# Rotary halves swapped by VectorE instead of a permutation matmul, sums of squares on VectorE alone, and the first four items interleaved, in a hybrid encoder layer

## The diff under test

- The features of q and k are stored in another order, set on the host by permuting the columns of `w_in` and the gains: 0 to 15, 32 to 47, 16 to 31, 48 to 127. The two rotary halves then begin at partitions 0 and 32. `pswap`, the matmul into `ppq` and its semaphore go; VectorE does two 32-partition products in place of one, each reading one group of 32 partitions and writing the other. The tables and POOL's two operations have 64 partitions.
- POOL no longer adds squares. VectorE adds both halves of a pair to `xacc`, each after the one before.
- TensorE does the first four items together, quarter by quarter (`pe_first_items`).
- `X_FROM[1]` goes from 0 to 2: squares of block 1 stand at items 2 to 5, its sum and root after item 6. SP loads block 1 once weight unit 1 has landed (before: unit 0).
- POOL does the reordering for head 0 ahead of its waits for the end of the projection. `q16` and `PT` change places in memory.

```diff
-X_FROM = {1: 0, 2: 8, 3: 16, ...
+X_FROM = {1: 2, 2: 8, 3: 16, ...
...
-            h.wait_ge(d_w[0], 16)
+            h.wait_ge(d_w[1], 16)
             sp_load_x(h, 1, 0)
...
-        def pool_x_sum(h, m):
...
-            h.tensor_tensor(out=t1[p][:], in0=ot[it.ot][0:32, :], in1=cosT[:, tsl], op=ALU.mult).then_inc(s_t1, 1)
+            h.tensor_tensor(out=t1[p][:], in0=ot[it.ot][0:64, :], in1=cosT[:, tsl], op=ALU.mult).then_inc(s_t1, 1)
...
-            for m in range(8):
-                pool_x_sum(h, m)
             loaded = 4
             for n in range(len(ITEMS) + 2):
-                if n in X_SQUARES:
-                    pool_x_sum(h, X_SQUARES[n])
-                    pool_x_sum(h, X_SQUARES[n] + 1)
                 if n == 12:
                     pool_load_unit(h, loaded)
...
-            h.wait_ge(s_acc, len(ITEMS))
...
+            h.wait_ge(s_fe, 8)
+            h.wait_ge(s_p0, 16)
             h.wait_ge(s_fq, 8)
             for hd in range(8 + 1):
+                if hd == 1:
+                    h.wait_ge(s_acc, len(ITEMS))
...
+        def pe_first_items(h):
+            h.wait_ge(d_w[0], 16)
+            h.wait_ge(d_w[1], 16)
+            for quarter in range(4):
+                h.wait_ge(s_h, quarter + 1)
+                for it in ITEMS[:NA]:
+                    for c in range(4 * quarter, 4 * quarter + 4):
+                        m = h.matmul(pacc[it.n][:].rearrange("p (u e) -> p u e", u=2),
+                                     lhsT=tokens(it)[:, c, 128 * it.tile:128 * it.tile + 128], rhs=wbf[:, 0:2, c, :],
+                                     start=c == 0, stop=c == 15)
...
-                    h.matmul(ppq[q % 2][:], lhsT=pswap[:], rhs=ot[it.ot][:], start=True, stop=True).then_inc(s_ppq, 1)
...
             if m >= 2:
...
+                h.wait_ge(s_xh, m - 1)
             h.activation(out=sqb[m % 2][:], in_=xq[n % NXQ][:, 2 * (m % 2):2 * (m % 2) + 2, :],
...
+            h.wait_ge(s_xh, m)
+            h.tensor_tensor(out=acc[:], in0=acc[:], in1=sq2[:, 0, :], op=ALU.add).then_inc(s_xa, 1)
+            h.wait_ge(s_xa, 7 * block + k)
+            h.tensor_tensor(out=acc[:], in0=acc[:], in1=sq2[:, 1, :], op=ALU.add).then_inc(s_xh, 1)
...
-                    h.tensor_tensor(out=t2[it.q % NS][:], in0=ppq[it.q % 2][0:32, :], in1=sinT[:, tsl],
+                    h.tensor_tensor(out=t2[it.q % NS][0:32, :], in0=ot[it.ot][32:64, :], in1=sinT[32:64, tsl], op=ALU.mult)
+                    h.tensor_tensor(out=t2[it.q % NS][32:64, :], in0=ot[it.ot][0:32, :], in1=sinT[0:32, tsl],
                                     op=ALU.mult).then_inc(s_t2, 1)
```

More of the change, by code:

```diff
@@ L780, in pe_x_sum @@
         def pe_x_sum(h, block):
-            h.wait_ge(s_xa, 7 * block + 7)
+            h.wait_ge(s_xh, 8 * block + 8)
             if block >= 2:
@@ L856, in pe_proj @@
             pe_x_sum(h, 0)
-            for n in range(len(ITEMS) + 2):
+            pe_first_items(h)
+            for n in range(NA, len(ITEMS) + 2):
                 if n < len(ITEMS):
@@ L940, in pe_program @@
         def pe_program(h):
-            h.wait_ge(d_c, 128)
+            h.wait_ge(d_c, 112)
             pe_proj(h)
@@ L1092, in dve_x_pair @@
             block, k = m // 8, m % 8
+            acc, sq2 = xacc[block % 2], sqb[m % 2]
             h.wait_ge(s_xs, m + 1)
-            if k == 0 and block >= 2:
-                h.wait_ge(s_sum, block - 1)
-            out = xacc[block % 2][:] if k == 0 else sqb[m % 2][:, 0, :]
-            h.tensor_tensor(out=out, in0=sqb[m % 2][:, 0, :], in1=sqb[m % 2][:, 1, :], op=ALU.add).then_inc(s_xh, 1)
+            if k == 0:
+                if block >= 2:
+                    h.wait_ge(s_sum, block - 1)
+                h.tensor_tensor(out=acc[:], in0=sq2[:, 0, :], in1=sq2[:, 1, :], op=ALU.add).then_inc(s_xh, 1)
+                return
+            h.wait_ge(s_xh, m)
+            h.tensor_tensor(out=acc[:], in0=acc[:], in1=sq2[:, 0, :], op=ALU.add).then_inc(s_xa, 1)
+            h.wait_ge(s_xa, 7 * block + k)
+            h.tensor_tensor(out=acc[:], in0=acc[:], in1=sq2[:, 1, :], op=ALU.add).then_inc(s_xh, 1)
         def dve_x_norm(h, block):
@@ L1353, in make_in_maps @@
     ones = np.ones((128, 128), dtype=np.float32).astype(BF)
[L1354 to L1358 removed]
+    order = np.r_[0:16, 32:48, 16:32, 48:128]
+    w_qk = w_in[0][:, :2048].reshape(DM, 16, 128)[:, :, order].reshape(DM, 2048)
+    w_all = np.concatenate([w_qk, w_in[0][:, 2048:]], axis=1)
     shared = dict(
         rms_g=np.ascontiguousarray(rms_gain[0].reshape(16, 128).T),
[L1361 to L1363 removed]
+        w_in=np.ascontiguousarray(w_all.reshape(16, 128, 24, 256).transpose(2, 1, 0, 3)).reshape(24, 128, 4096),
+        qg=np.ascontiguousarray(q_norm_gain[0].reshape(128)[order].reshape(128, 1)),
+        kg=np.ascontiguousarray(k_norm_gain[0].reshape(128)[order].reshape(128, 1)),
         w_f=np.ascontiguousarray(w_fourier[0]),
         w_out=np.ascontiguousarray(w_out[0]),
[L1366 removed]
+        ident=ident, ones=ones, onesf=np.ones((128, 128), dtype=np.float32),
     )
```

79 lines of the change are left out of this document (24 added, 55 removed).

## What the kernel has to compute

```
h = rmsnorm(x, rms_gain)                       # over the 2048 features
q, k, v, g_a, u_f, g_f = split(h @ w_in)       # 4 x 1024 columns, then 2 x 1024
q = rope(rmsnorm_128(q, q_norm_gain)); k = rope(rmsnorm_128(k, k_norm_gain))
# rope on features 0..31 of each head of 128:
#   x1, x2, rest = x[:16], x[16:32], x[32:]
#   out = concat(x1*cos - x2*sin, x1*sin + x2*cos, rest)
attn = mixture over (window, dilation) in (128,1), (512,4), (2048,16), times silu(g_a)
four = real(fft2(u_f per group of 256 channels)) @ w_fourier, times silu(g_f)
y = x + concat(attn, four) @ w_out
```

## Where the time went without the edit

| | |
|---|---|
| timed runs, median (lowest to highest) | 1574.01 us (1570.23 to 1574.72) |
| the profiled execution | 1566.48 us |
| its span on the slowest core (core 4) | 1564.6 us |
| spans of the cores 0 to 7 | 1562.5, 1547.6, 1564.2, 1546.3, 1564.6, 1545.8, 1562.6, 1550.2 us |
| TensorE, VectorE, ScalarE, POOL busy | 93%, 40%, 33%, 27% |
| projection, start to first attention matmul | 0 to 1047.5 us |

### One profiled run, no edit

How to read it: one execution, slowest core, us unless ns; L and a number is a source line. 1 busy time by engine, 2 the same in 40 slices (tenths; PEclk the granted TensorE clock), 3 DMA queues, 4 the chain that set the end, 5 groups by cost and what they waited for, 6 DMA issues and landing times.

```text
span 1564.6 us, 23659 instructions; the slowest of 8 cores (1545.8 to 1564.6 us)
## 1 busy us (share of the span) xinstructions
PE 1460.5 (93%) x7425; PEld 713.1 (46%) x7556; DVE 620.1 (40%) x816; ACT 520.3 (33%) x851; POOL 419.9 (27%) x313
## 2 busy tenths in 40 slices
PE   0999899989999999999999999988999899899999
PEld 0344344434444444444444455545666544344444
DVE  2663243252270333333320488815666625112211
ACT  2352342331452444444431222245777600000000
POOL 2231210220220666666660233303343210100000
PEclk9999999999999999999999999998999999999999
DMA  9676756234734223223336423269775495975554
GB/s 205 199 218 212 135 173 192 67 135 148 143 115 105 60 63 74 62 68 75 75 87 156 108 85 91 58 204 261 225 196 198 158 253 93 173 190 160 151 154 142
DMA packets 148500, 221.66 MB, mean 142 GB/s; under 512 B 10720, under 2 KB 112736, under 8 KB 137568
## 3 DMA queue, kind: packets, MB, share of 16 engines
q1 hardware_dynamic: 126224, 177.68, 36.3%
q0 software_dynamic: 22160, 42.47, 17.2%
HBM read 203.86 MB, written 58.72 MB: 168 GB/s over the span
## 4 chain that ended last, share of the span: by engine, by line
PE 73%; DMA 9%; DVE 5%; ACT 5%; issue 3%; POOL 3%; SPq 1%; ACTq 0%; DVEq 0%; POOLq 0%
PE ps_pacc L815 37%; PE ps_py L988 12%; PE ps_pacc L811 8%; PE ps_po L972 5%; DMA sb_xr<-x_own 3%; DMA sb_xq<-x_t 3%; DVE sb_sqb L1097 2%; POOL sb_xacc L683 2%; PE ps_pnum L936 2%; ACT sb_sqb L1004 2%; PE ps_psc L899 2%; PE ps_pden L938 2%; PE ps_psc L895 2%; DMA VR<-sb_ot 1%; DVE sb_hTb L1108 1%
## 5 line engine op out<-in xcount | busy, mean ns | idle before, releaser
L815 PE MATMUL ps_pacc<-sb_hTa,sb_wbf 128*128 128x512 bf16 x2505 | 562.3, 380 | 3.0 <-issue 0.2
L815 PEld LDWEIGHTS ps_pacc<-sb_hTa,sb_wbf 128*128 128x128 bf16 x2560 | 251.0, 98 | 304.5 <-issue 5.8
L815 PE MATMUL ps_pacc<-sb_hTb,sb_wbf 128*128 128x512 bf16 x753 | 169.3, 381 | 0.8
L683 POOL TENSOR_TENSOR sb_xacc<-sb_xacc,sb_sqb 128x512 f32<-128x512 f32 x70 | 88.6, 1265 | 172.7 <-DVE sb_sqb L1097 172.6
L696 POOL TENSOR_TENSOR sb_ot<-sb_t 32x512 bf16<-32x512 f32 x80 | 100.5, 1256 | 113.1 <-DVE sb_t L1191 112.7
L988 PE MATMUL ps_py<-sb_wo,sb_mixA 128*128 128x512 bf16 x503 | 120.7, 380 | 10.3 <-DVE sb_yo L1248 8.2
L1078 ACT ACTIVATE sb_PT<-ps_psc 128x512 bf16<-128x512 f32 x192 | 110.6, 596 | 46.9 <-PE ps_psc L899 46.9
L811 PE MATMUL ps_pacc<-sb_wbf,sb_hTa 128*128 128x512 bf16 x512 | 116.7, 391 | 6.8 <-DVE sb_hTa L1108 6.8
L988 PE MATMUL ps_py<-sb_wo,sb_mixF 128*128 128x512 bf16 x501 | 121.0, 382 | 0.5
L1248 DVE TENSOR_TENSOR sb_yo<-ps_py,sb_xr 128x512 f32<-128x512 f32 x64 | 44.3, 692 | 188.5 <-PE ps_py L988 123.0
L815 PEld LDWEIGHTS ps_pacc<-sb_hTb,sb_wbf 128*128 128x128 bf16 x768 | 75.6, 98 | 92.9 <-issue 3.4
(11 more groups left out here) (88 smaller groups left out, 1597.0 us busy)
## 6 DMA issues: line engine op xcount, KB each, us to landing
sb_xq<-x_t SPq DMA_DIRECT2D x40, 1024.0 KB, 11.0
sb_wbf<-w_in POOLq DMA_DIRECT2D x32, 1024.0 KB, 10.2
sb_xr<-x_own SPq DMA_DIRECT2D x64, 256.0 KB, 3.5
y<-sb_yo SPq DMA_DIRECT2D x64, 256.0 KB, 2.5
VR<-sb_ot SPq DMA_DIRECT2D x64, 128.0 KB, 4.4
KS<-sb_ot SPq DMA_DIRECT2D x64, 128.0 KB, 2.0
US<-sb_ug SPq DMA_DIRECT2D x64, 128.0 KB, 1.9
sb_kT<-KS SPq DMA_DIRECT2D x8, 1024.0 KB, 6.4
```

Source lines behind the costliest of these rows:

```text
L683: h.tensor_tensor(out=xacc[block % 2][:], in0=xacc[block % 2][:], in1=sqb[m % 2][:, 0, :], op=ALU.add).then_inc(s_xa, 1)
L815: m = h.matmul(pacc[a][:], lhsT=wbf[:, sl, c, 128 * it.sub:128 * it.sub + 128], rhs=src[:, c, :], start=c == 0, stop=c == 15)
```

## Forecast, written ahead of the run

TensorE, busy 93% of the span, was taken as the bound. Terms 17.3 - 2.5 + 8.7 - 5 + 0.5 = 19.0 us less gave 1547.5 for the profiled execution, 1555 us as timed median, range 1541 to 1570.

## Timing with the edit

New time over old: 0.987, so faster.

The changed kernel took **1554.9 us** (median of four runs; the kernel before beside them 1574.4), ratio 0.987 with an interval of 0.984 to 0.990. The forecast was 1555 with a range of 1541 to 1570. Medians in this document are over all executions of a kernel, while ratios leave out those in which the cores of one die ran slow, here one of 1717.9 us.

A forecast was written before the change was run, and what follows sets the result against it.

The forecast's parts named there:

- 1, the permutation: q/k stage: 80 permutation matmuls of 0.216 us leave TensorE, 17.3 us gained; items go from 3.89 to 3.67 us.
- Something else holding the item at 3.89: Rival, q/k stage: ScalarE and VectorE keep the cadence, so the gain is 1.7 us and the time 1572; chance 0.03.
- 2, the ring: q/k stage: POOL's two operations and VectorE's two halves exclude each other, 3.69 us an item against TensorE's 3.67; 2.5 us lost.
- The rival's 3.97: Rival, q/k stage: halves of 0.69 make the rotation ring set the pace, losing 19 us instead of 2.5: 1571.5; chance 0.14.
- roughly 5 us: q/k stage: an accumulator is handed back this long before TensorE wants it, absorbing the ring's lag of 2 to 7 us.
- the rival of 1676: Rival, q/k stage: crossing partition groups doubles a half to 1.38 us, ring 5.28 us, 124 us lost; chance 0.05.
- the 2.4 taken and the 11: Rotary tables of twice the bytes: first rotation 2.4 us later, absorbed; at the end, a load some 11 us late, 6 reaching TensorE.
- 3, sums of squares: Later blocks' waits: six small ones go, 5.8 us, blocks 4 and 7 gain 1.5 each; together 8.7 us gained.
- 4, the start: First matmul at 33 us, but the fifth weight load, issued earlier, delays x of block 1; 5 us lost.
- four items share each quarter: Start: 16 matmuls, 6.9 us at the low clock, against 2.7 us a normalized quarter, so waits for quarters end.
- Then the moved table number counts: Start: one item, not three, is left behind block 1's sum; item 8 follows normalization, ending at 83.4 instead of 80.7 us.
- 5, head 0: POOL's earlier reordering ends a 6.83 us wait, but TensorE then waits for the values of dilation 16; 0.5 us gained.

The follow-up runs named there:

- the second eviction: Changed kernel with VectorE's eviction of each q or k item done once more into a scratch buffer: 1553.7 us, ratio 0.9917 to the kernel before.
- one half twice: Changed kernel with VectorE's first half of each item's swap done once more into a scratch buffer: 1593.1 us, ratio 1.015 to the kernel before.
- second set: The changed kernel run again without edit, on another chip beside the kernel before: 1538.8 us, ratio 0.9831.
- Sums alone with the fifth unit held: Kernel before with sums of squares on VectorE alone and POOL's fifth weight load held behind x of block 1: 1553.1 us, ratio 0.9926.
- with the unit held: Changed kernel with POOL's fifth weight load held back by one wait, behind x of block 1: 1532.8 us, ratio 0.9794; repeated, 0.9818.
- first set: The changed kernel's original measurement, beside the kernel before: 1554.9 us, ratio 0.987.
- the kernel before, once more: The kernel before, run again without edit for a second trace: ratio 0.9996.
- The swap alone: Kernel before with only the new feature order, two VectorE halves and no permutation; POOL's sums, start and head 0 as before: 1545.4 us, ratio 0.9875.
- moving the copy back: Changed kernel with the fifth weight load held and POOL's reordering of q for head 0 at its old place: ratio 0.9827, against 0.9818 without that move.

## Looking back

### Why the prediction was right, and where it was wrong

**1, the permutation: right.** 307.4 to 289.9, 17.5 us for 17.3; items 3.67 us apart. Something else holding the item at 3.89 is refuted.

**2, the ring: the mechanism right, the term mis-sized.** Forecast 2.5 us lost, measured 0. "I take 0.62 and get 3.69 us" averaged the two halves and took POOL's multiply at its full 1.15; in truth there are two rings, 3.53 and 3.76 us, and in the shorter one, where VectorE's first half comes ahead of the multiply, that costs only 1.02. The stage held its 3.67 with a mixture of both. Taken as a mean, such a mixture can follow any pace down to 3.53; that the order settles itself so is argued from the rows, not isolated. The rival's 3.97 is no ring of this kernel: the worst order, forced by the second eviction, gave 3.76, or 3.81 with POOL's weight loads in it. But the margin is thin, as one more half showed. For the "roughly 5 us" by which an accumulator is handed back early no run gives the figure; with one half twice POOL's additions stretch over 334.2 us and TensorE's sums over 330.9 (core 4), so some 3 us were absorbed there. On the crossing of partition groups: in the rows a half that follows the other starts when that one's record has ended (610.78, after 609.56 + 1.20) and takes its full 0.68 when POOL does not hold it. That it starts only then is what the Trainium skill, "VectorE: DVE Perf Modes", section "Two Vector instructions with no wait between them", says. The trace agrees on that step: operations that stay on the same groups start before the record ahead has ended, the sixteen that normalize in 10.69 us, 0.66 apart with 0.75 each. The result that the rival drew from it, a loss of 19 us, did not come. Crossing itself doubled nothing: 0.68 us, and the rival of 1676 is refuted.

POOL's first rotation waited 16.8 us for the tables in place of 12.3: 4.5 us more, between the 2.4 taken and the 11 that a load twice as long would give. The Trainium skill, "SBUF — State Buffer", section "Door 1: The DMA port swizzle", has the transfer take twice as long for twice the bytes. This trace can't decide it: 0.79 MB in a wait of 12 us are 66 GB/s, a fifth of the 332 of the earlier trace rows, so much of the wait was not this transfer's own. The measured 4.5 us would fit a doubling of a part of it as well. No time was lost behind it, as the stage is 289.9 us.

**3, sums of squares: mechanism right, size too small.** The waits of blocks 2, 3, 5, 6, 8 and 9 are gone, as forecast (on three cores of the second set block 3 keeps 0.1 to 0.5 us), block 7 keeps 4.0 to 5.7. Block 4 was put at 4 us left. In the second set it had none on four cores and 2.0 to 3.9 on the others, in the first 6.03 on the slowest core, no less than the 5.44 of the earlier trace rows. The kernel before had the same split: in its first trace 5.4 to 8.1 us on four cores, 0.5 on the other four. From the sum of block 2 to the first sum of q the kernel before took 497.1 - 94.4 = 402.7 us (medians of the cores), the changed one 492.2 - 99.9 = 392.3 in the second set: 10.4 us gained for the 8.7 forecast (the term's own parts, 1.5 + 1.5 + 5.8, make 8.8). Sums alone with the fifth unit held brought the first sum of q 13.1 us forward, of which 39.4 - 33.6 = 5.8 is the earlier first matmul.

**4, the start: the delay and its size right, two of its steps worth nothing.** First matmul 33.5 (forecast 33), seven items done 61.6 (60), sum 70.2 (69.1), wait 8.6 (7 to 10), low clock after it. The last quarter of block 1 landed at 62.5 to 65.4 (64.5). The sum of block 2 came at 99.9 in place of 94.4, 5.5 us later for the 5 forecast. That the fifth unit is what delays x of block 1 is shown by holding it: the quarter landed some 6 us earlier, and the wait fell from 8.0 to 2.9 us. That four items share each quarter gained nothing, as the weight unit hides the waits for quarters anyway. "Then the moved table number counts" was not borne out where it was tried: with the unit held the old place gave the same time. From the kernel before to the changed one, the first sum of q went 497.1 to 492.2, 4.9 us earlier; terms 3 and 4 gave 3.7.

**5, head 0: the next wait right, the gain mis-sized.** The wait changed its releaser from POOL to the transfer: 8.0 us on the slowest core, 3.9 to 6.8 on the others, forecast about 7. The term has 0.5 us gained. The stages have 3.8 with the copy moved, of which 2.1 are in the scores and 1.7 in a low clock at the start of the Fourier transform that no step counted; the whole times of that pair do not resolve it.

**What no step foresaw.** First, the clock of the first set. On core 6, of the windows of 2 us with TensorE fully busy, 39 had 0.75 to 0.90 of the clock (in the first trace of the kernel before at most 4 a core, next to long waits); 39 x 2 x 0.19 = 15 us in that execution. They stand at the same times on pairs of cores, 0 and 1, 2 and 3, 4 and 5, 6 and 7. On the three chips of the experiments no trace shows them. On one of these the changed kernel is at 0.9831; by the terms' own sum (19.0 of 1566.5) it should be at 0.988. So the steps undervalued the change by some 7 us, and in the first set about as much was missing again (0.987 for 0.9831): the exact hit is a coincidence. The table has the missing part ahead of the q/k stage, with the first sum of q at 503.8 in the first set and 492.2 in the second, and most stretches stand there. That the clock took it is argued from the traces, not isolated.

Of the 7 us the stages explain some 3: their medians add up to 22 us gained, the ratio to 26. The rest is open; the timed median stands 7 us above the profiled execution for the kernel before, once more, and at it for the changed one in its second set.

Second, the stretch from the last sum of q to the first scores grew by 3.5 us (237.1 to 240.6), most of it in the Fourier groups (118.5 to 122.5 us), where TensorE waits longer for ScalarE's evictions. TensorE's waits in the whole stretch went from 2.7 to 6.3 us, while ScalarE's own waits for its stores hardly changed (8.4 to 9.5 us before, 8.3 to 11.7 after). The swap alone grew by 0.6 us, the sums alone not; moving the copy back changed nothing. Its cause stays open.

Third, the scores took 1.9 us less and the stretch to the output projection 1.7 less, which goes with the place of the copy (term 5); the output projection itself did not change.

Still open too: whether holding the fifth unit is a gain to be had for certain (the stage times say 5 to 6 us at the first sum of q, the whole times 2 to 6), and why some cores wait at block 4 and others do not, in the kernel before as in the changed one.

### What to carry to other kernels

Work that leaves TensorE's stream is gained in full only while the ring that takes it over stays under TensorE's pace; put one more such operation on it, as here with a half, to see how far the edge is. When a change empties an engine's queue, look at which transfers it now issues earlier, and what those delay: here the fifth weight load. A wait that ends is followed by the next one behind it; ask for its time before counting the gain.

### What the runs showed of the hardware

- Two engines' SBUF operations that exclude each other cost less than their sum alone: a held one of 0.68 us takes about 0.55 after its release, POOL's of 1.16 us about 1.02. The record of a held operation holds the wait too, 1.6 us for 0.68.
- A longer operation that does not exclude (0.75 us, PSUM input) cost 0.14 us an item (3.81 for 3.67) through the order it imposed, a shorter one that does (0.68 us) 0.52 (4.19 for 3.67).
- In one set of executions TensorE, fully busy, was granted 0.81 of its clock in stretches of 4 to 15 us, where all other traces show 0.50 (1.2 GHz) and 1.00 (2.4 GHz) alone. The two cores of a pair had them at the same times; the same code on another chip had 1.00 in those places.
- After one and the same wait of 2.6 us TensorE was granted 0.50 for 3.4 us in some executions of a stage and 1.00 in others.
